# One token order for the stored input and a strided column pick for each attention group, in the projection stage of a decoder layer

**Trace summary.** The page is one execution under the profiler, slowest core; times in us unless marked ns, Lnnn a source line. Parts: engine busy times, 40 slices in busy tenths (PEclk is TensorE's granted clock), DMA queues, the critical chain, the costliest instruction groups (busy, mean ns, idle before and its releaser), DMA issues. The chain is left out here.

```text
span 2209.9 us, 32707 instructions
## 1 busy us (share of the span) xinstructions
PE 1953.1 (88%) x12968; PEld 1817.0 (82%) x12968; DVE 978.2 (44%) x2030; ACT 666.5 (30%) x1541; POOL 258.7 (12%) x594
## 2 busy tenths in 40 slices
PE   5899979845699489879899898799999999999997
PEld 4888979834599289779899898799889998899886
DVE  5545444254320643444354024454555454545454
ACT  4434333310310531344343012333222321322221
POOL 1623224061110300000000000000000000000000
PEclk9999989957655599999999599899999999999999
DMA  4120101011333152220122410122111211121102
GB/s 136 43 62 19 41 20 53 8 26 11 103 96 82 42 185 86 68 67 20 62 81 81 130 39 20 49 59 59 29 58 30 58 31 57 29 58 56 32 20 80
DMA packets 137187, 126.53 MB, mean 57 GB/s; under 512 B 15732, under 2 KB 129408, under 8 KB 137058
## 3 DMA queue, kind: packets, MB, share of 16 engines
q1 hardware_dynamic: 131490, 110.53, 16.9%
q0 software_dynamic: 5584, 14.44, 2.1%
HBM read 112.63 MB, written 10.60 MB: 56 GB/s over the span
## 5 line engine op out<-in xcount | busy, mean ns | idle before, releaser
L2350 PE MATMUL bank<-XH,WH 128*128 128x352 f32 x1056 | 343.1, 325 | 0.0
L2350 PE MATMUL bank<-XL,WH 128*128 128x352 f32 x1056 | 339.1, 321 | 0.0
L2350 PE MATMUL bank<-XH,WL 128*128 128x352 f32 x1056 | 338.9, 321 | 0.0
L1834 PE MATMUL bank<-WH,XH 128*128 128x256 f32 (+1 forms) x864 | 249.7, 289 | 19.5 <-DVE WL L1740 19.5
L1834 PE MATMUL bank<-WL,XH 128*128 128x256 f32 (+1 forms) x864 | 246.0, 285 | 0.0
L1834 PE MATMUL bank<-WH,XL 128*128 128x256 f32 (+1 forms) x864 | 244.3, 283 | 0.0
L587 PE MATMUL bank<-WH,XH 128*128 128x256 f32 x720 | 216.3, 300 | 0.0
L2281 DVE TENSOR_TENSOR hres<-hres,bank 128x512 f32<-128x512 f32 (+1 forms) x198 | 135.6, 685 | 175.7 <-PE bank L2374 175.5
L587 PE MATMUL bank<-WL,XH 128*128 128x256 f32 x720 | 209.0, 290 | 0.0
L587 PE MATMUL bank<-WH,XL 128*128 128x256 f32 x720 | 207.8, 289 | 0.0
L2350 PEld LDWEIGHTS bank<-XH,WH 128*128 128x128 f32 x1056 | 198.7, 188 | 1.2
(11 more groups left out here) (440 smaller groups left out, 3426.2 us busy)
## 6 DMA issues: line engine op xcount, KB each, us to landing
wstage<-w_up SPq DMA_DIRECT2D x44, 512.0 KB, 5.1
ring<-cache_mem_kv SPq DMA_DIRECT2D x64, 256.0 KB, 2.9
dstage<-w_down POOLq DMA_DIRECT2D x22, 512.0 KB
wstage<-w_in SPq DMA_DIRECT2D x10, 1024.0 KB, 5.5
ringS<-cache_kv_dil SPq DMA_DIRECT2D x16, 512.0 KB, 6.9
wstage<-w_xkv SPq DMA_DIRECT2D x8, 1024.0 KB, 5.5
ringS<-cache_kv_dil SPq DMA_DIRECT2D x48, 128.0 KB, 3.4
xin<-x_prompt SPq DMA_DIRECT2D x8, 512.0 KB, 3.8
```

The lines of the kernel that those rows point to most:

```text
L1834: ins = nc.tensor.matmul(MM[s % 3][:r, 0:WB], x[:, k, cols], w[:, b % 2, k], start=k == 0 and i == 0, stop=k == KT - 1 and i == 2)
L2350: ins = nc.tensor.matmul(bank[3 * g + j][:, 0:CH], w[:, slot, k, P * g:P * g + P], x[:, k, CH * j:CH * j + CH], start=k == 0 and i == 0, s ...
```

**Starting point.**

| | value |
|---|---|
| median of 3 runs | 2213.84 us (2211.4 to 2214.07) |
| profiled execution, its own time | 2211.4 us |
| its span, first to last instruction | 2209.9 us |
| mean granted clock of PE | 0.901 |
| PE matmul busy | 1953.1 us, 88% |
| PE weight loads busy (beside the matmuls) | 1817.0 us, 82% |
| DVE / ACT / POOL busy | 978.2 / 666.5 / 258.7 us |
| DMA | 126.53 MB, mean 57 GB/s |

**Task.**

```python
ATTN_GROUPS = ((128, 1), (512, 4), (2048, 16))       # (window, dilation)
z = xn @ p['w_in']                                    # q | k | v | u
q = rope_partial(rmsnorm(q, p['q_norm']), pos) * (HEAD_DIM ** -0.5)
k = rope_partial(rmsnorm(k, p['k_norm']), pos)
for g, (win, dil) in enumerate(ATTN_GROUPS):
    o, lse = dilated_attn_prompt(qg, kg, vg, win, dil)
    new_kv.append(jnp.stack([kg[:, L - keep:], vg[:, L - keep:]], axis=2))
# dilated_attn_prompt: tokens of one residue modulo dil attend only to each other,
# in blocks of win // dil = 128 queries over the own and the previous block of keys
y, h_re, h_im = s5_scan(u, s0_re, s0_im, p)
```

**Modification.** The input is now stored in its natural order, and each block picks the 128 tokens of a tile by a start and a stride: stride 1 for group 0, 4 for group 1, 8 for group 2 and for u. The 32 decode tokens stay adjacent. A stride of 4 float32 is 16 bytes within a partition, one of 8 is 32 bytes. The tiles of group 1 are now halves of a residue modulo 4, so an odd tile has two key tiles and an even one a single one.

```diff
-def natural(ap, t):
-    return ap[..., P * t:P * t + P] if t < NT else ap[..., SEQ:T]
-def residue(ap, t):
-    return ap[..., t:SEQ:NT] if t < NT else ap[..., SEQ:T]
+STRIDE = [1, 4, 8, 8]
+def first_token(order, t):
+    return (P * t, t // 2 + 4 * P * (t % 2), t, t)[order]
+def columns(ap, order, t):
+    if t == NT:
+        return ap[..., SEQ:T]
+    first = first_token(order, t)
+    return ap[..., first:first + STRIDE[order] * (P - 1) + 1:STRIDE[order]]
...
-            if g == 1:
-                return [i % 4, i % 4 + 4]
-            return [i - 1, i] if g == 0 and i > 0 else [i]
-        start = [TILES * 2 + 8 + 3 * i // 2 for i in range(NT)]
-        start += [TILES * (3 * g + 2) + 2 + 2 * i for g in (1, 2) for i in range(NT)]
+            return [i - 1, i] if (g == 0 and i > 0) or (g == 1 and i % 2) else [i]
+        start = [TILES * (3 * (a // NT) + 2) + 2 + 2 * (a % NT) for a in range(G * NT)]
...
-                src = I["x_prompt"][0, i:SEQ:NT, :] if i < NT else \
+                src = I["x_prompt"][0, P * i:P * i + P, :] if i < NT else \
...
-                        for m in range(NT):
-                            sp.dma_start(V[:, m], V0[16 * m:16 * m + 16]).then_inc(v0_rg, 16)
...
-                    dst = (natural if g else residue)((qT, kT)[b % 3], t)
+                dst = (qT, kT)[b % 3][:, :, P * t:P * t + n] if t < NT else qkS[:, g, b % 3]
...
-                        dst = (V if g else V0)[:n, t] if t < NT else vS[:n, g]
+                        dst = V[:n, t] if t < NT else vS[:n, g]
...
-                r = rope[:n, t]
+                r = rope[:n, g * NT + t if t < NT else G * NT]
...
-                if g == 0:
-                    pe.wait_ge(v0_rg, 16 * NT)
-                else:
-                    pe.wait_ge(ev, TILES * (3 * g + 2) + (i if g == 2 else min(kt[-1], i + 4)) + 1)
+                pe.wait_ge(ev, TILES * (3 * g + 2) + i + 1)
...
-                        xh, xl = natural(XH[:, k], t), natural(XL[:, k], t)
+                        xh, xl = columns(XH[:, k], g, t), columns(XL[:, k], g, t)
...
+    elif g == 1:
+        parts = [(stat.rearrange("(h p r) v -> p h r v", h=2, r=4)[:, h, :, vs], slice(NT + h, 2 * NT, 2))
+                 for h in range(2)]
...
-            return (residue if g else natural)(X[:, 2 * g:2 * g + 2], t), P
+            return columns(X[:, 2 * g:2 * g + 2], g, t), P
...
-    return [(dst[t::NT], (112, 64, 0)[g], P)]
+    if g == 0:
+        return [(dst, 0, P)] if t == NT - 1 else []
+    if g == 1:
+        return [(dst[t // 2:t // 2 + 4 * (P - 1) + 1:4], 0, P)] if t % 2 else []
+    return [(dst[t:t + 8 * (P - 1) + 1:8], 0, P)]
...
-            S["mask"] = sa("mask", [P, 6 * P])
-            S["rope"] = sa("rope", [P, TILES, 32])
+            S["mask"] = sa("mask", [P, 3 * P])
+            S["rope"] = sa("rope", [P, G * NT + 1, 32])
```

More of the change, by code:

```diff
@@ L134, in block_project @@
         v_st = sem("v_st")
-        v0_st, v0_rg = sem("v0_st"), sem("v0_rg")
         at_s = sem("at_s")
@@ L152, in block_project @@
         take_at = {b * TILES + t + 3: q for q, (b, t) in enumerate(QK)}
-        V0 = U[:].rearrange("p g t h -> p (g t h)").rearrange("p (t e) -> p t e", t=NT)
         def wcols(b):
@@ L215, in _ @@
                         stored[q % 4] += 16
-                if b == 2:
-                    sp.wait_ge(ev, s + 1)
-                    if t == NT - 1:
-                        for m in range(NT):
-                            sp.dma_start(V[:, m], V0[16 * m:16 * m + 16]).then_inc(v0_rg, 16)
-                    for dst, lo, hi in cache_rows(O, 0, t, 1):
-                        sp.dma_start(dst, V0[lo:hi, t] if t < NT else vS[lo:hi, 0]).then_inc(v0_st, 16)
-                elif b % 3 == 2 and b < 9:
+                if b % 3 == 2 and b < 9:
                     for dst, lo, hi in cache_rows(O, b // 3, t, 1):
@@ L232, in _ @@
             sp.wait_ge(v_st, vs)
-            sp.wait_ge(v0_st, 16 * TILES)
         @blk.gpsimd
@@ L270, in _ @@
                     scale(norm_at[s])
-        v_stores = [sum(16 * len(cache_rows(O, gg, t, 1)) for gg in range(1, g) for t in range(TILES))
+        v_stores = [sum(16 * len(cache_rows(O, gg, t, 1)) for gg in range(g) for t in range(TILES))
                     for g in range(G + 1)]
@@ L335, in take_q_or_k @@
                 src = TR[q % 2][:, 0:2 * P].rearrange("p (k n) -> p k n", k=2)[:, :, :n]
-                if t < NT:
-                    dst = (natural if g else residue)((qT, kT)[b % 3], t)
-                else:
-                    dst = qkS[:, g, b % 3]
+                dst = (qT, kT)[b % 3][:, :, P * t:P * t + n] if t < NT else qkS[:, g, b % 3]
                 nc.scalar.activation(dst, src, ACT.Copy).then_inc(z_T, 1)
@@ L349, in _ @@
                     if b == 9:
-                        if t == 0:
-                            act.wait_ge(v0_st, 16 * TILES)
-                            act.wait_ge(v0_rg, 16 * NT)
                         dst = U[:, :, t] if t < NT else US[:, :].rearrange("p (g h) -> p g h", g=16)
@@ L362, in _ @@
                         if t == 0 and g:
-                            if g > 1:
-                                act.wait_ge(v_st, v_stores[g])
+                            act.wait_ge(v_st, v_stores[g])
                             act.wait_ge(at_pv, NT * g)
-                        dst = (V if g else V0)[:n, t] if t < NT else vS[:n, g]
+                        dst = V[:n, t] if t < NT else vS[:n, g]
                     act.wait_ge(mm, s + 1)
@@ L420, in norm_and_rotate @@
                 b, t = QK[q]
-                kind, n = b % 3, rows(t)
+                g, kind, n = b // 3, b % 3, rows(t)
                 z = zn[:n, q % 4].rearrange("p (h e) -> p h e", h=H)
@@ L438, in mask_and_max @@
                 nk = P * len(key_tiles(g, i))
-                at = (2 * P - nk, P * (3 if i < 4 else 2), 5 * P)[g]
-                m = mask[:, at:at + nk]
+                m = mask[:, 0:2 * P] if nk == 2 * P else (mask[:, P:2 * P] if g < 2 else mask[:, 2 * P:3 * P])
                 dve.wait_ge(at_s, a + 1)
@@ L528, in scores @@
                     pe.wait_ge(at_mask, a)
[L529 to L532, removed]
                 for h in (0, 1, 2, 3):
@@ L536, in scores @@
                                            qT[e0:e0 + E, h // 2, P * i:P * i + P],
-                                           keys[e0:e0 + E, h // 2],
+                                           kT[e0:e0 + E, h // 2, P * kt[0]:P * kt[0] + nk],
                                            start=True, stop=True)
@@ L573, in _ @@
                 b, t = s // TILES, s % TILES
-                n = rows(t)
+                g, n = b // 3, rows(t)
                 if b < 10:
@@ L1113, in stat_dmas @@
         parts = [(stat.rearrange("(t p) v -> p t v", p=P)[:, :, vs], slice(0, NT))]
+    elif g == 1:
+        parts = [(stat.rearrange("(h p r) v -> p h r v", h=2, r=4)[:, h, :, vs], slice(NT + h, 2 * NT, 2))
+                 for h in range(2)]
     else:
-        parts = [(stat.rearrange("(p t) v -> p t v", t=NT)[:, :, vs], slice(g * NT, g * NT + NT))]
+        parts = [(stat.rearrange("(p t) v -> p t v", t=NT)[:, :, vs], slice(2 * NT, 3 * NT))]
     for dram, ts in parts:
@@ L1416, in place @@
             if kind == "y":
-                return residue(X[:, 6:8], i), rows(i)
+                return columns(X[:, 6:8], 3, i), rows(i)
             if kind == "s":
@@ L2536, in shape_constants @@
     own = np.where(k <= q, 0, NEG)
-    halves = [np.where((2 * (q - k) + c >= 0) & (2 * (q - k) + c <= P), 0, NEG) for c in (1, 0, -1)]
     pair = np.where((k % 2 == q % 2) & (k <= q), 0, NEG)
[L2539 to L2542, removed]
+    mask = np.concatenate([prev, own, pair], 1).astype(np.float32)
+    pos = np.zeros((P, G * NT + 1), np.int64)
+    for g in range(G):
+        for t in range(NT):
+            pos[:, g * NT + t] = first_token(g, t) + STRIDE[g] * np.arange(P)
+    pos[:TS, G * NT] = PAST + np.arange(TS) % DT
     inv = np.power(np.float32(500000.0), -np.arange(8, dtype=np.float32) * np.float32(2.0) / np.float32(16))
```

**Estimate beforehand.** PE was taken to bound the projection stage; +138 us for strided loads, -7 for narrower tiles and -24 for waits and clock gave +107 on 2211.4, 2318 us. Own range 2298 to 2338; 8 times in 10, 2255 to 2378.

**After the run.** Change in run time: +5.8%.

The changed kernel takes 2343.36 us (median of 4 runs, 2342.54 to 2344.59), the kernel before 2213.95 us (4 runs, 2211.4 to 2215.89). The ratio is 1.0585, with a 95% interval of 1.0571 to 1.06: 129 us slower.

A forecast was written before the change was run, and what follows sets the result against it.

The forecast's parts named there:

- Direction and bound: Whole kernel: slower with chance 0.86, because PE sets the pace of the projection stage and dearer instructions go into the total.
- The first term: Blocks 3 to 9: 1344 strided weight loads put matmuls 222 ns apart in place of 119.4, +138 us.
- the middle of two rows: Strided load's price in blocks 3 to 9: between DVE's 207 ns and ACT's 237 ns from `block_mix`, taken as 222 ns.
- Waits and clock: PE in the strided blocks: longer steps take back three quarters of 32 us of waits and lower clock, -24 us.
- Narrower tiles: Attention of group 1: four of eight tiles go from 256 keys to 128, 1.74 us a tile, -7 us.
- Group 0's earlier start at no cost: Attention of group 0 moves from steps 26 to 36 to steps 20 to 34; costed at nothing.
- The sum: Whole kernel: +138 - 7 - 24 = +107 us on 2211.4 us, giving 2318 us.
- Rival 1: Blocks 3 to 9: strided weight loads cost nothing extra, -12 us, 2199 us, not slower; chance 0.14.
- Rival 2: Only the 32-byte stride costs: 768 loads of blocks 6 to 9 at 222 ns, +58 us, 2269 us; chance 0.10.
- Rival 3: Strided stretch: PE's clock also falls to 1.2 GHz, some 600 other loads dearer, +54 us on top, 2372 us; chance 0.10.
- The signs named in advance: Changed kernel's trace: strided matmuls about 222 ns apart, loads about 0.30 us, last matmul near 540 us, clock above 0.9.

**Why the prediction was right, and where it was off.**

- **Direction and bound.** PE's distance from matmul to matmul set the pace and went into the total one for one, as read from the earlier trace rows. 2343 us is 25 us above the forecast of 2318. It lies in the range (2255 to 2378), outside the forecast's own (2298 to 2338) by 5 us.
- **The first term, the load's price, was under-sized.** Forecast 222 ns and +138 us; measured 235 ns for stride 4 and 242 for stride 8, and 576 x 115.6 + 768 x 122.6 = +161 us. The step that was mis-sized is the choice of the middle of two rows. ACT's row alone, 237 ns, gave 1344 x 0.1176 = 158, within 3 us; DVE's, an operation with two inputs, drew the middle down. That ACT's row came so near may be luck: it is a write, and the moving side, a read by PE itself, has another rule.
- **Waits and clock**, forecast -24 us; measured about -27. The waits fell by 15.9 us (20.9 to 5.0, all kinds). The 56 full steps, at 2.82 us each where the clock is up, would have taken 157.9 us before and took 165.9; those 8.0 us of lower clock came back. Between the steps some 3 us more came back: the strides alone, in the kernel before, brought the stage 135.2 us, and 154.9 + 6.7 - 8.0 - 15.2 of waits would be 138.4. That these 3 us are the clock's is an estimate; the earlier trace rows allow 0.02 x 149 + 0.18 x 52 = 12 us of lower clock in all.
- **Narrower tiles**, forecast -7 us: -7.8 by the pair of kernels with strides and the late start, which also ends 2.2 us earlier ahead of block 3.
- **Group 0's earlier start at no cost**: true here, within 1 us of the stage's end, but only seen under the long steps. Block 3 starts 6.2 us later, with three tiles more ahead of it. With adjacent loads the early start's stage ends 11.7 us later, in one profiled pair whose totals don't differ.
- **The sum** for the stage: forecast +107; measured +161.6 for the loads (154.9 inside the full steps, 6.7 behind them), about -27 for waits and clock, -7.8 for the tiles and -3 for the rest, +123.4. So the first term missed by 24 us, and the others, each a little larger than forecast or put at nothing, took 7 of them back: that part is luck. The other 9 us up to the 2343 are within the variation behind the stage.
- **Rival 1** (strided loads are free): out, the distance is 235 to 242 ns. The rule by the number of columns alone, which the prediction names there, holds for adjacent columns and not for these: 0.335 us against 0.19 for 128. The price of 2199 us that the rival had was too low as well: with adjacent loads the kernel takes 2210.
- **Rival 2** (only 32 bytes cost): out, stride 4 takes 235 ns, and stride 3 174. The Trainium skill, "SBUF — State Buffer", in its note on cachelines, calls a stride of up to 4 fp32 free. The measurement decides: of the strides tried, only 2 is free here, and only on the stationary side.
- **Rival 3** (the clock falls too): out. The clock is 1.00 from 140.6 to 556 us, with the moving side at half its pace. And a fall would not have made the strided loads dearer, as the 240 ns at 0.50 show.
- **The signs named in advance**: loads of 0.335 us, not 0.30; the last matmul at 555, not near 540; 242 ns for stride 8, 5 above the 237 that the prediction took as its upper row; all three are the first term again. Blocks 0 to 2 at their old distance where the clock is up, decode steps at 115 to 121 ns, the waits for `PT` nearly gone and the clock up came as named.

**What to carry to other kernels.**

Where weight loads are only just hidden behind the moving operand, the layout of the stationary slice is part of the inner loop: take the stride from a table like the one above before giving up a stored order for it. A stored order that serves one consumer adjacent and the others at stride 2 of float32 kept the full pace here. A wait or an order costs nothing only while its cover lasts; try it again when the steps around it get shorter.

**What the runs showed that was not expected.**

- The stationary load's price is flat from 16 bytes on (222 to 242 ns for 128 columns) and doesn't follow PE's clock: 240 ns at a granted clock of 0.50.
- The moving side has another rule: stride 2 already takes 230 ns for 256 columns, where the stationary side is free, and stride 8 takes 220.
- ACT's strided write is as dear with 16 bytes (0.64 us for 256 columns) as with 32.
- Executions of one program differ by up to 14 us behind a stage whose end agrees within 1 us (before and its repeat).
